# Recurrent layer with two feed-forward blocks: the first norm on unnormalised rows, high parts of the weights first, and x on the weight queue

## What was changed

Three things change together.

**x's place.** ACT no longer issues x. SP issues its halves ahead of the condition chunks numbered 4 and 8 (counted from 0), and the first two weight chunks (`raw`) ahead of chunk 6, where they stood ahead of chunk 8.

**The first norm.** `first_products` multiplies gain times x, without the root and without the shift. The shift (one column for the prompt, 8 for the samples) and bias columns are appended, so that each half has 266 columns (`ZH`). ACT copies the result into `z_up` (`first_copy`), POOL multiplies it by the root and adds the samples' shifts (`scaled`), and `first_pair` makes the hidden rows of this pair, after the chunk at place 4 of the turn (`FIRST_PAIR_AT`). The chunk at place 4 and later ones still need normalised rows: DVE and ACT make them in `first_prompt`, `first_low` and the sample steps, interleaved with the last group.

**High parts first.** `product` (where it isn't given `ready`) waits for `w_hi_ready`, does its 32 matmuls with `w_h`, and only then waits for `w_lo_ready` and does the 16 with `w_l`. `modulation` does 8 with `w_h` and then 8 with `w_l` in the same way.

```diff
-S_HID1 = S_XN1 + KT // 2 + KT
+S_HID1 = S_XN1 + 2 + KT
+FIRST_PAIR_AT = 4
...
-                elif c == 8:
+                if c in (4, 8):
+                    tiles = slice((c - 4) // 4 * (KT // 2), ((c - 4) // 4 + 1) * (KT // 2))
+                    sp_.dma_start(x[:, tiles, :], xT[:, tiles, :]).then_inc(x_in[(c - 4) // 4], 16)
+                elif c == 6:
                     for n in range(2):
                         load(C_FFI1 + n, C_FFI1 + n, ff1_in[n])
...
+            for n in range(PRE):
+                scaled(1 + n, 0, n, T_FFI1, 0, z_up, S_XN1)
...
-                pe.wait_ge(w_lo_ready, c_expr + 1)
+                pe.wait_ge(w_lo_ready if ready is not None else w_hi_ready, c_expr + 1)
...
+                if ready is None:
+                    for i in range(n):
+                        w = slice(i * P, (i + 1) * P)
+                        for b in (xh, xl):
+                            for hf in range(2):
+                                nc.tensor.matmul(out[:, hf, 0:HALF], wh[:, w],
+                                                 b[:, k0 + i, hf * HALF:(hf + 1) * HALF],
+                                                 start=first and i == 0 and b is xh, stop=False)
+                    pe.wait_ge(w_lo_ready, c_expr + 1)
+                    for i in range(n):
+                        w = slice(i * P, (i + 1) * P)
+                        for hf in range(2):
+                            ins = nc.tensor.matmul(out[:, hf, 0:HALF], wl[:, w],
+                                                   xh[:, k0 + i, hf * HALF:(hf + 1) * HALF],
+                                                   start=False, stop=last and i == n - 1)
+                    ins.then_inc(chunk_done, 1)
+                    return
...
-                        pe.wait_ge(lo_ready, S_XN1 + 3 * g + 2 + kt % 2)
+                        pe.wait_ge(fz_lo, kt + 1)
...
+            first_back(0)
+            first_rows(4)
+            first_rows(5)
+            first_products(0)
+            first_rows(6)
+            first_rows(7)
             first_sums()
-            for c in range(4, 6):
-                first_rows(c)
-            first_back(0)
+            first_back(1)
+            first_rows(8)
             first_spread()
...
+            first_rows(9)
+            first_products(1)
+            first_rows(10)
+            first_rows(11)
             first_back(2)
-            for c in range(12, 14):
-                first_rows(c)
-            first_products(1)
-            for c in range(14, 16):
-                first_rows(c)
+            first_rows(12)
+            first_rows(13)
+            first_products(2)
+            first_rows(14)
+            first_rows(15)
             first_back(3)
             first_rows(16)
-            first_products(2)
+            first_products(3)
             first_back(4)
-            first_products(3)
...
+                V.tensor_tensor(xn_l[:, pair, T:T + NB + 1], shifts, xn_h[:, pair, T:T + NB + 1], ALU.subtract)
...
+                    V.scalar_tensor_tensor(xn_l[:, kt, 0:NP_], x[:, kt, 0:NP_], gain[:, kt, 0:1], xn_h[:, kt, 0:NP_],
+                                           ALU.mult, ALU.subtract).then_inc(fz_lo, 1)
...
+            for kt in range(4):
+                first_prompt(kt)
+            first_low(0)
+            first_prompt(4)
+            first_low(1)
+            first_prompt(5)
             first_mods(3)
-            first_norm(3)
+            first_gain(3)
+            first_raw(3)
             split(C_FFI1 + 2, C_FFI1 + 2)
```

More of the change, by code:

```diff
@@ L538, in _ @@
                 load_state(n)
[L540 to L557, removed]
+            scaled(3, 1, 0, T_MIX, M_NORM2, z_mix, S_XN2)
             nc.gpsimd.tensor_copy(convs[:, :, 0:CONV_W - 2, :], stc[:, :, 1:CONV_W - 1, :]).then_inc(conv_kept, 1)
@@ L641, in modulation @@
             def modulation(c, c_expr, out, n):
[L644 to L646 removed]
+                for s, (ready, w) in enumerate(((w_hi_ready, w_h[c % RING]), (w_lo_ready, w_l[c % RING]))):
+                    pe.wait_ge(ready, c_expr + 1)
+                    for kt in range(KT):
                         ins = nc.tensor.matmul(out[0:NR, n * P:(n + 1) * P], cs_hl[:, kt, :],
@@ L842, in turn @@
                             product(c, i * len(pattern) + c, t, i * (n_p // 2) + t // 2, xn_h, xn_l, 0, KT,
-                                    ready=xn_split if k == 0 and not first else None)
+                                    ready=xn_split if k == (FIRST_PAIR_AT if k0 else -1 if first else 0) else None)
                             n += 1
@@ L1236, in _ @@
-            first_take(0)
+                shifts = mod[:, 4 * g:4 * g + 4, :].rearrange("p (k a) n -> p k a n", a=2)[:, :, 1, :]
+                act.wait_ge(fz_gain, g + 1)
+                A(xn_h[:, pair, T:T + NB + 1], shifts, ACT.Copy).then_inc(fz_shift, 1)
+                act.wait_ge(fz_rows, g + 1)
+                A(xn_h[:, pair, NP_:T], ys[:, pair, :], ACT.Copy)
+                for kt in (2 * g, 2 * g + 1):
+                    A(xn_h[:, kt, 0:NP_], x[:, kt, 0:NP_], ACT.Identity, scale=gain[:, kt, 0:1]).then_inc(fz_hi, 1)
@@ L1237, in _, with first_copy @@
+            def first_copy(n):
+                act.wait_ge(chunk_done, C_FFI1 + n + 1)
+                A(two(z_tile(z_up, n)), big[n][:, :, 0:ZH], ACT.Copy).then_inc(evac[n], 1)
+            act.wait_ge(pad_zero, 2)
+            first_take(0)
+            first_squares(0)
+            first_raw(0)
+            split(C_FFI1, C_FFI1, arrivals(C_FFI1))
+            split(C_FFI1 + 1, C_FFI1 + 1, arrivals(C_FFI1 + 1))
+            first_squares(1)
+            first_take(1)
             act.wait_ge(job_done, 1)
@@ L1611, in ffn, with turn @@
                     low(s_hid, hid_l[:, 0, :], up[:, 0:T], hid_h[:, 0, :])
+                def turn(i, pattern=pattern, k0=0):
+                    for k, kind in enumerate(pattern):
+                        if k < k0:
+                            continue
+                        step(k, cb + k, tbase + PRE * (tbase != T_FFI1) + pattern[:k].count("P"), i, kind,
+                             k + 1 < len(pattern))
+                        if k0 and k == FIRST_PAIR_AT:
+                            first_pair()
+                        if k == TURN_BACK + 1 and "M" in pattern and not (isinstance(i, int) and i == 0):
+                            mods(i)
+                first = 1 if tbase == 0 else 0
+                if first:
+                    turn(0, UP1_TURN0, PRE)
+                else:
+                    first_pair()
                     cb += PRE
@@ new lines, in first_prompt, with first_low @@
+            def first_prompt(kt):
+                if kt >= 4:
+                    dve.wait_ge(lo_ready, S_XN1 + LOW_AT[kt - 4] + 1)
+                V.scalar_tensor_tensor(tb[kt % 4][:, 0:NP_], x[:, kt, 0:NP_], gain[:, kt, 0:1], z_root(z_up),
+                                       ALU.mult, ALU.mult).then_inc(nrm_ready, 1)
+            def first_low(kt):
+                dve.wait_ge(hi_ready, S_XN1 + LOW_AT[kt] + 1)
+                V.scalar_tensor_tensor(xn_l[:, kt, 0:NP_], tb[kt % 4][:, 0:NP_], mod[:, 2 * kt + 1, 0:1],
+                                       xn_h[:, kt, 0:NP_], ALU.add, ALU.subtract).then_inc(lo_ready, 1)
@@ L1757, in _ @@
+            first_low(2)
+            first_low_samples(0)
+            first_prompt(6)
+            first_low(3)
+            first_prompt(7)
+            split(C_FFI1 + 3, C_FFI1 + 3)
+            first_low(4)
+            first_low(5)
+            first_low_samples(1)
+            first_low(6)
+            first_low(7)
             first_mods(4)
```

240 lines of the change are left out of this document (139 added, 101 removed).

## The program it belongs to

```python
mod = (silu(c) @ w_ada + b_ada).reshape(bsz, 9, 1, 1024)   # shift, scale and gate of each sublayer
x = x + 0.5 * gate1 * swiglu(rms(x, g1) * (1 + scale1) + shift1, wf1i, wf1o)
x = x + gate2 * mixer(rms(x, g2) * (1 + scale2) + shift2, ...)     # RG-LRU beside mLSTM
x = x + 0.5 * gate3 * swiglu(rms(x, g3) * (1 + scale3) + shift3, wf2i, wf2o)
y = rms(x, g_final)
```

## Where the time went without the edit

| what | value |
|---|---|
| runs | 1446.06, 1447.4, 1447.16 us, median 1447.16 |
| profiled execution | 1447.3 us, its span 1445.5 us, so 1.8 us lie around the span |
| PE busy | 1411.6 us of the span (98%) |
| DVE, ACT, POOL busy | 727.6, 560.3, 74.1 us |
| DMA | 174.04 MB, mean 120 GB/s |

### Profiler output for the unedited kernel

One profiled execution on the slowest core, in us unless ns is written; L12 is line 12 of the kernel. 1 busy time (PEld: TensorE's weight loads), 2 busy tenths in 40 slices (PEclk: granted clock), 3 DMA queues, 4 the chain that ended last, 5 costly groups with the idle time before them and its releaser, 6 DMA issues.

```text
span 1445.5 us, 29322 instructions
## 1 busy us (share of the span) xinstructions
PE 1411.6 (98%) x11956; PEld 1378.5 (95%) x11956; DVE 727.6 (50%) x1253; ACT 560.3 (39%) x819; POOL 74.1 (5%) x148
## 2 busy tenths in 40 slices
PE   5999999999999999999999999999999999999997
PEld 4899999999999999999998989999999999999997
DVE  4645454445443676674475666744663333333333
ACT  4534443444232478723444435432452232222221
POOL 1000000000000020000012212200010000000000
PEclk9999999999999999999999999999999999999999
DMA  9455555545323422223253525433222322322331
GB/s 372 129 163 163 155 168 164 161 158 160 110 80 105 139 74 88 74 93 106 78 155 117 173 82 168 151 91 88 88 88 89 98 89 87 95 90 82 94 91 60
DMA packets 50743, 174.04 MB, mean 120 GB/s; under 512 B 6737, under 2 KB 8849, under 8 KB 50289
## 3 DMA queue, kind: packets, MB, share of 16 engines
q1 hardware_dynamic: 44352, 151.68, 33.7%
q0 software_dynamic: 6032, 19.25, 4.1%
q10 hardware_dynamic: 288, 2.13, 0.4%
HBM read 161.28 MB, written 11.75 MB: 120 GB/s over the span
## 4 chain that ended last, share of the span: by engine, by line
PE 88%; DVE 6%; ACT 3%; issue 1%; DMA 1%; POOL 0%; SPq 0%; DVEq 0%; ACTq 0%; POOLq 0%
PE big L629 76%; PE bank L647 2%; DVE w_l L1457 1%; PE bank L958 1%; PE bank L967 1%; PE big L696 1%; PE bank L973 1%; PE big L716 1%; DMA adaw<-w_ada 1%; DVE xn_l L1537 1%; PE bank L991 1%; PE bank L926 1%; PE bank L945 0%; PE bank L762 0%; ACT w_h L1035 0%
## 5 line engine op out<-in xcount | busy, mean ns | idle before, releaser
L1457 DVE TENSOR_TENSOR w_l<-raw,w_h 128x1024 fp32r<-128x1024 f32 (+2 forms) x272 | 321.4, 1186 | 352.2 <-ACT w_h L1036 347.8
L629 PE MATMUL big<-xn_h,w_h 128*128 128x260 f32 x2224 | 452.2, 285 | 5.0 <-DVE w_l L1457 4.4
L629 PE MATMUL big<-xn_l,w_h 128*128 128x260 f32 x2224 | 450.1, 283 | 0.0
L629 PE MATMUL big<-xn_h,w_l 128*128 128x260 f32 x2224 | 447.4, 282 | 0.0
L1036 ACT ACTIVATE w_h<-raw 128x1024 fp32r<-128x1024 f32 (+2 forms) x272 | 276.2, 1020 | 233.8 <-PE big L629 232.4
L629 PEld LDWEIGHTS big<-xn_h,w_h 128*128 128x128 f32 x2224 | 343.0, 188 | 9.5 <-issue 4.5
L629 PEld LDWEIGHTS big<-xn_h,w_l 128*128 128x128 f32 x2224 | 344.7, 189 | 0.0
L629 PEld LDWEIGHTS big<-xn_l,w_h 128*128 128x128 f32 x2224 | 342.6, 188 | 0.0
L629 PE MATMUL big<-hid_h,w_h 128*128 128x260 f32 x660 | 133.3, 283 | 0.0
L629 PE MATMUL big<-hid_h,w_l 128*128 128x260 f32 x660 | 132.7, 282 | 0.0
L629 PE MATMUL big<-hid_l,w_h 128*128 128x260 f32 x660 | 132.7, 282 | 0.0
(11 more groups left out here) (364 smaller groups left out, 1508.6 us busy)
## 6 DMA issues: line engine op xcount, KB each, us to landing
raw<-ff_in SPq DMA_DIRECT2D x88, 512.0 KB, 3.6
raw<-w_mix SPq DMA_DIRECT2D x81, 512.0 KB, 3.7
raw<-w_ada SPq DMA_DIRECT2D x55, 512.0 KB, 3.7
raw<-ff_out SPq DMA_DIRECT2D x32, 512.0 KB, 3.5
adaw<-w_ada SPq DMA_DIRECT2D x17, 512.0 KB, 14.2
cst_c<-st_C POOLq DMA_DIRECT2D x32, 256.0 KB, 4.2
o_Cs<-cst_c POOLq DMA_DIRECT2D x32, 256.0 KB, 3.3
raw<-ff_out SPq DMA_DIRECT2D x16, 384.0 KB, 3.2
```

What stands on the lines that cost most here:

```text
L629: ins = nc.tensor.matmul(out[:, hf, 0:HALF], a[:, w], b[:, k0 + i, hf * HALF:(hf + 1) * HALF], start=first and i == 0 and s == 0, stop=las ...
L1457: V.tensor_tensor(w_l[c % RING][:, from_:width], raw[:, c % RING, from_:width], w_h[c % RING][:, from_:width], ALU.subtract).then_inc(w_lo ...
```

## On the chip

Change in run time: +0.27%.

The changed kernel takes 1450.55 us (median of 10 runs, 1449.6 to 1451.49) against 1446.66 us before (10 runs, 1444.95 to 1447.46): a ratio of 1.0027, 95% interval 1.0019 to 1.0035. That is slower by 3.9 us; the forecast was 1452.8 in a range of 1446.5 to 1457.5. The span of the profiled execution grew from 1445.5 to 1448.9 us.

A forecast was written before the change was run, and what follows sets the result against it. PE, busy 98% of the span, was taken as the bound, with losses where it waits or runs at lower clock. 1447.3 + 8.1 + 0.2 + 3.4 - 6.0 = 1453.0, median 1452.8 us, range 1446.5 to 1457.5.

The forecast's parts named there:

- The chain of the front: Start: products(1), (2), (3) begin at 32.6, 41.2, 50.7 and place 4 at 62.2, against 54.14 before: +8.1 us.
- Group 0 is done by then: Front, ahead of products(1): group 0 is finished when x's second half lands at 23.8, so squares and adds end at 27.6.
- eight operations: DVE's list behind group 2's low parts: prompt rows and low parts of 128x512, 5.8 us with a small copy, to 47.7.
- Place 4 waits for its own `w_l`, and DVE has ahead of it: End of the front: DVE's list from 51.4 takes 10.8 us, so place 4 starts at 62.2.
- POOL at 0: Multiplication by the root: hidden behind the chunk at place 4, costing 0; without that cover 4.5 us.
- The clock, +3.4 of two stretches: Front: PE's idle times bring two half-clock stretches of 1.7 us each, +3.4, bounds 0 and 6.8.
- the rival's four: Front: half clock at every batch, four stretches costing 6.8 us, 1456.4 us in all; chance 0.12.
- once or twice: Sign in the front: the granted clock shows 0.50 once or twice between 35 and 70 us.
- x on SP's queue: Start of the front: x's second half lands at 23.8, with 1 us either way.
- High parts first, -6.0: Products: waits for `w_l` vanish, twelve giving 4.6 us and one 1.4, together -6.0; lower bound 3.7.
- the place of 1075: At 1075.42: a `w_l` wait of 1.21 us falls away, giving 1.4.
- wait in the middle of a chunk: Each product: the new wait costs PE 0.05 us over at most 249 chunks, 12.4, total 1465.2; chance 0.05.

The follow-up runs named there:

- the front alone: The changed kernel with product and modulation as before (low parts waited for ahead of the chunk): 1459.57 us, ratio 1.0088 to the kernel before.
- x early: The changed kernel with x issued by ACT at its start, as before the change: 1453.91 us, ratio 1.0047 to the kernel before.
- the order alone: The kernel before with the new matmul order in product and modulation, still waiting for low parts ahead of the whole chunk: 1443.35 us, ratio 0.9975.
- four repairs: The changed kernel with PE's rows ahead, fill matmuls, an earlier ACT table load and POOL's first multiplication held back: 1445.36 us, ratio 0.9996 to the kernel before.

## Review

### Why the prediction was right

The direction and both mechanisms held; two sizes were off and partly cancelled. In the profiled executions the front cost 13.2 us (10.6 and 2.6) where the forecast had 11.7 (8.1, 0.2 and 3.4), and the new order gave back 9.8 instead of 6.0. That the time came within 2.3 us of 1452.8 is in part luck: with the front as forecast and 9.8 given back, the growth would have been 1.9 and not 3.4.

- **The chain of the front.** Forecast 32.6, 41.2, 50.7 and 62.2, measured 33.3, 42.1, 52.4 and 64.8. The period of group 2 was 8.8 against 8.6. Of the 2.6 at place 4, 0.7 were there at products(1). The step "Group 0 is done by then" was wrong: products(0) and the rows behind them kept PE until the sums could start at 28.33, 0.5 after DVE's adds ended at 27.81. Group 3 came 0.8 later still, since products(2) ran at half clock, 4.63 instead of 3.06, and the transposes of group 3 waited behind it. DVE had done its eight operations and waited:

```profile
49.24 0.20 DVE L1776 TENSOR_TENSOR mod<-bank,badat 128x36 f32<-128x36 f32 x1 [0.98 <-PE bank L805]
```

The rest lies in the list behind the last low part, which I put at 10.8 and which took 11.8. One wait of 0.91 for ACT and the subtraction for place 4 are in it, so DVE was not busy without a break as forecast:

```profile
56.81 0.75 DVE L1818 SCALAR_TENSOR_TENSOR xn_l<-tb,mod,xn_h 128x512 fp32r<-128x512 f32 x1 [0.91 <-ACT xn_h L1280]
...
62.83 1.89 DVE L1536 TENSOR_TENSOR w_l<-raw,w_h 128x1024 fp32r<-128x1024 f32 x1
```

- **"Place 4 waits for its own `w_l`, and DVE has ahead of it".** Half the cause: cutting DVE's part alone gave nothing, cutting ACT's too gave 3.5. ACT's copy came after a table load that I had not listed:

```profile
59.87 1.28 ACT L1188 ACT_TABLE_LOAD   x1
...
61.27 2.96 ACT L1071 ACTIVATE w_h<-raw 128x1024 fp32r<-128x1024 f32 x3
```

- **POOL at 0.** Nearly: the chunk at place 4 covers its length, but its first operations met the subtraction for place 4 (the 1.89 above, 0.67 more than the 1.22 it usually takes):

```profile
62.38 1.26 POOL L528 TENSOR_TENSOR z_up<-z_up 128x512 f32<-128x512 f32 x1 [56.01 <-DVE xn_l L1818]
63.60 1.18 POOL L529 TENSOR_TENSOR z_up<-z_up,rs 128x8 f32<-128x8 f32 x1
...
68.09 0.20 POOL L529 TENSOR_TENSOR z_up<-z_up,rs 128x8 f32<-128x8 f32 x1
```

- **The clock, +3.4 of two stretches.** By the windows more than three (13 us near half rate between 43 and 71), close to the rival's four, and not the once or twice that I had named as a sign. What they cost is less than the rival's 6.8. By their lengths products(2) lost 1.5, of which the 0.98 above went on to group 3 (DVE's list would have held it for the rest), and place 4 lost 2.6, while the 1.5 of products(3) ended in a wait that was there anyway. That is 3.6 in all, 1.0 of it counted at place 4 above: the forecast's 3.4 came out by luck, from twice as many stretches of which about half cost nothing. Filling the idle times gave 1.2 and 2.6 us, the fills themselves having cost some of it. By the Trainium skill, "TensorE: Matmul & The Clock Gate", "HAM oscillation — how this bites in real kernels", waits between batches sent a kernel's array back to half clock, so that every batch started cold. The trace agrees in part: place 4, behind 4.58, starts cold; products(2) and (3), behind 2.20 and 2.63, start at full rate and fall about a microsecond later; products(1), behind 0.86, and products(2) of the front alone, behind 2.19, run at full rate throughout.
- **x on SP's queue.** Put by the landing of its second half alone (23.8, measured 24.03). What the move is worth was not priced: in ACT's new order x's old place costs 2.9 us (x early), since x ahead of the first condition chunks delays group 0.
- **High parts first, -6.0: the term that was mis-sized.** Measured -9.8 in the trace. The waits went as said, with one exception: the place of 1075 in the earlier trace rows now waits for an ACT copy, 0.57, so it gave some 0.7 and not 1.4:

```profile
1079.90 0.48 PE L641 MATMUL big<-xn_h,w_h 128*128 128x260 f32 x2 [0.57 <-ACT tb L1168]
```

The part that I did not see is the step of the matmuls in the new order, some 0.014 us a chunk, 3.4 us in all (the order alone); 9.8 less this leaves 6.4 for the waits that I put at 6.0. No wait in the middle of a chunk cost anything, so that rival is out: the last two matmuls with `w_h` of the first product behind place 4 and the first with `w_l` lie 0.24 apart, the usual step of two.

```profile
77.82 0.41 PE L641 MATMUL big<-xn_l,w_h 128*128 128x260 f32 x2
78.06 2.09 PE L648 MATMUL big<-xn_h,w_l 128*128 128x260 f32 x16
```

The sum by measured terms: 10.6 to place 4, 2.6 in it, 9.8 back: 3.4, the growth of the span.

### What to carry to other kernels

A reordering that lets an engine start on the half of its operands that is ready first is worth trying alone: here it gave 10 us, a third of it by faster steps whose cause is open, and the front that came with it lost 13. Work that replaces a wait (unnormalised rows) must take work off the list of the engines that are late; here the normalised rows were still made, so that DVE and ACT did the norm twice ahead of the same chunk. When a run shows one engine as the last to release, cut it by itself before believing it: two lists of the same length hide each other.

### What the runs showed of the hardware that was not expected

- The same matmuls in another order (all with `w_h`, then all with `w_l`) step 5.74 instead of 5.76 us a chunk in the chunks shown, with no wait in either, and give 3.4 us over the kernel; the cause is open.
- DVE and POOL slow each other: a DVE subtraction of 128x1024 took 1.89 instead of 1.22 beside a POOL multiplication, and a POOL operation of 128x8 took 1.18, with 0.20 where DVE was idle. By the Trainium skill, "SBUF — State Buffer", "SBUF: two separate sides", a DVE operation with two SBUF inputs and a POOL operation that reads SBUF share a pair of ports under an exclusive lock, so that the loser waits for a whole instruction. The trace agrees: the POOL multiplication ends at 63.64 and the subtraction, begun at 62.83, takes 0.67 more; with POOL held back it takes its usual time (four repairs).
- The granted clock can fall behind an idle time when PE is already busy again: products(2) begin at 42.12 at full rate (3.14 would be their length), and the fall shows in the stretch from 43 on, with PE busy 4.00 of 4.00. Behind nearly the same idle time it did not fall in the front alone (2.19 against 2.20; clock 1.00 from 43 to 47).
